# Regrouping VectorE's work in the gaps of a top-k chain: the order of weight splits and gathered dot products

## The edit

The table of strings, in which "L" is a low and "D" a dot in the order of their issue, becomes two tables of counts per gap. In each gap all lows are now issued first, then the dots. The number of lows and dots in a unit stays as it was, but for units 11 to 15 their places are others: lows per gap 3, 0, 3, 1, 3, 1, 1 become 2, 2, 2, 2, 2, 1, 1, and the dots of gaps 0, 2, 4 now stand in gaps 2, 4, 6 (in unit 15, gaps 0 and 4 become 2 and 4). In unit 10 the places are the same, and the dot is last in its gap instead of between two lows (gap 4) or ahead of one (gap 6). Units 0 to 9 issue the same work in the same order.

```diff
-UNIT_FILL = ([("L", "", "L", "", "L", "L", "")] * 2 + [("L", "L", "L", "", "L", "L", "")]
-             + [("L", "L", "L", "L", "L", "L", "")] * 7 + [("LL", "LL", "LL", "LL", "LDL", "LL", "DL")]
-             + [("LDLL", "", "LDLL", "L", "LDLL", "L", "L")] * 4 + [("LDLL", "", "LLL", "L", "LDLL", "L", "L")])
-UNIT_TAIL = ("L", "L", "L", "L", "L", "", "")
+UNIT_LOWS = ([(1, 0, 1, 0, 1, 1, 0)] * 2 + [(1, 1, 1, 0, 1, 1, 0)] + [(1, 1, 1, 1, 1, 1, 0)] * 7
+             + [(2, 2, 2, 2, 2, 2, 1)] + [(2, 2, 2, 2, 2, 1, 1)] * 5)
+UNIT_DOTS = ([(0,) * 7] * (PEER_H + 2) + [(0, 0, 0, 0, 1, 0, 1)] + [(0, 0, 1, 0, 1, 0, 1)] * 4
+             + [(0, 0, 1, 0, 1, 0, 0)])
...
-                fills = UNIT_FILL[i] if head else UNIT_TAIL
+                lows = UNIT_LOWS[i] if head else (1, 1, 1, 1, 1, 0, 0)
+                dots = UNIT_DOTS[i] if head else (0,) * 7
...
                 def fill(gap):
-                    for work in fills[gap]:
-                        if work == "L":
-                            low(1)
-                        else:
-                            dot()
+                    low(lows[gap])
+                    for _ in range(dots[gap]):
+                        dot()
                     own.sync()
```

More of the change, by code:

```diff
@@ L129 @@
 WQ_LOWS = 5
-UNIT_FILL = ([("L", "", "L", "", "L", "L", "")] * 2 + [("L", "L", "L", "", "L", "L", "")]
-             + [("L", "L", "L", "L", "L", "L", "")] * 7 + [("LL", "LL", "LL", "LL", "LDL", "LL", "DL")]
-             + [("LDLL", "", "LDLL", "L", "LDLL", "L", "L")] * 4 + [("LDLL", "", "LLL", "L", "LDLL", "L", "L")])
-UNIT_TAIL = ("L", "L", "L", "L", "L", "", "")
-assert WQ_LOWS + "".join(map("".join, UNIT_FILL)).count("L") == 2 * S_WQ - AHEAD + 2 * (HEAD_TRIPS - 1) * BODY
-assert "".join(map("".join, UNIT_FILL)).count("D") + len(DOT_PIECE) * (SPREAD_END - SPREAD0) == PAIRS
+UNIT_LOWS = ([(1, 0, 1, 0, 1, 1, 0)] * 2 + [(1, 1, 1, 0, 1, 1, 0)] + [(1, 1, 1, 1, 1, 1, 0)] * 7
+             + [(2, 2, 2, 2, 2, 2, 1)] + [(2, 2, 2, 2, 2, 1, 1)] * 5)
+UNIT_DOTS = ([(0,) * 7] * (PEER_H + 2) + [(0, 0, 0, 0, 1, 0, 1)] + [(0, 0, 1, 0, 1, 0, 1)] * 4
+             + [(0, 0, 1, 0, 1, 0, 0)])
+assert WQ_LOWS + sum(map(sum, UNIT_LOWS)) == 2 * S_WQ - AHEAD + 2 * (HEAD_TRIPS - 1) * BODY
+assert sum(map(sum, UNIT_DOTS)) + len(DOT_PIECE) * (SPREAD_END - SPREAD0) == PAIRS
 ACC_FROM, ACC_TO = 2, 119
```

## The computation

```python
def peer_ffn(x, wq, subkeys, u, v):
    q = (x @ wq).reshape(b, s, PEER_HEADS, 2, PEER_QUERY_DIM // 2)
    sc = jnp.einsum('bshtd,htkd->bshtk', q, subkeys).astype(jnp.float32)
    top_s, top_i = lax.top_k(sc, PEER_TOPK)
    cand = top_s[..., 0, :, None] + top_s[..., 1, None, :]
    best_s, best_c = lax.top_k(cand.reshape(b, s, PEER_HEADS, PEER_TOPK * PEER_TOPK), PEER_TOPK)
    ...
    idx = i1 * PEER_KEYS + i2
    gate = jax.nn.softmax(best_s, axis=-1)
    # per block of tokens
    hid = jnp.einsum('td,tkd->tk', xb, u[ib])
    act = jax.nn.gelu(hid, approximate=False) * gb
    return jnp.einsum('tk,tkd->td', act, v[ib])
```

## The kernel as it stood

| what | value |
|---|---|
| time, median of 3 | 3396.88 us (3395.96 to 3398.16) |
| profiled execution: its time, its span | 3398.16 us, 3396.4 us |
| granted TensorE clock, mean | 0.989 |
| busy: PE, DVE, ACT | 98%, 82%, 57% of the span |
| chain that ended last, by engine | PE 94%, DVE 4%, ACT 1%, DMA 1% |
| 640 to 720 us: PE's waits for lows (L1515) | 0.8 us, 2 waits, the longest 0.5 us |
| 640 to 720 us: DVE's waits for ScalarE's high halves (L529) | 4.3 us, 7 waits, the longest 1.1 us |

### Profiler output for the unedited kernel

One profiled execution on the slowest core, in us unless ns is written; L12 is line 12 of the kernel. 1 busy time (PEld: TensorE's weight loads), 2 busy tenths in 40 slices (PEclk: granted clock), 3 DMA queues, 4 the chain that ended last, 5 costly groups with the idle time before them and its releaser, 6 DMA issues.

```text
span 3396.4 us, 51704 instructions
## 1 busy us (share of the span) xinstructions
PE 3335.5 (98%) x19476; PEld 3002.8 (88%) x19476; DVE 2786.8 (82%) x3851; ACT 1927.2 (57%) x3370; POOL 482.1 (14%) x264
## 2 busy tenths in 40 slices
PE   8999999999999999999998999999999999999998
PEld 7888779999999988888887877999999998888887
DVE  4664658998999978889986746999899988888897
ACT  4555445555666655555555545555666665555555
POOL 0000000011222212223300000001122221222320
PEclk9999899999999999999999989999999999999999
DMA  6553245687999989999984334578799988999995
GB/s 255 180 180 137 86 157 186 247 342 297 343 363 360 361 319 356 360 362 376 379 310 149 118 124 156 196 273 336 291 362 360 361 338 342 352 362 364 378 378 217
DMA packets 169072, 969.02 MB, mean 285 GB/s; under 512 B 18896, under 2 KB 52688, under 8 KB 55376
## 3 DMA queue, kind: packets, MB, share of 16 engines
q1 hardware_dynamic: 132048, 698.61, 55.0%
q0 software_dynamic: 36864, 268.45, 20.8%
HBM read 951.26 MB, written 15.73 MB: 285 GB/s over the span
## 4 chain that ended last, share of the span: by engine, by line
PE 94%; DVE 4%; ACT 1%; DMA 1%; issue 0%; DVEq 0%; SPq 0%; ACTq 0%
PE ps L914 93%; DVE wl L1515 1%; PE ps L1101 0%; ACT wh L529 0%; DVE arena L1674 0%; DMA arena<-in_v,idx 0%; DVE xx L1533 0%; DVE arena L1640 0%; DMA kv_scratch<-arena 0%; DVE arena L1618 0%; DVE arena L1621 0%; DVE arena L1619 0%; ACT arena L587 0%; DMA arena<-in_memT 0%; PE ps L1136 0%
## 5 line engine op out<-in xcount | busy, mean ns | idle before, releaser
L1515 DVE TENSOR_TENSOR wl<-raw,wh 128x1024 fp32r<-128x1024 f32 x1264 | 1526.2, 1221 | 487.4 <-ACT wh L529 483.8
L914 PE MATMUL ps<-xx,wh 128*128 128x384 f32 (+1 forms) x5504 | 1711.5, 373 | 16.9 <-DVE wl L1515 10.5
L529 ACT ACTIVATE wh<-raw 128x1024 fp32r<-128x1024 f32 x1264 | 1333.6, 1057 | 619.1 <-PE ps L914 514.0
L914 PE MATMUL ps<-xx,wl 128*128 128x192 f32 (+1 forms) x5504 | 1424.0, 259 | 0.0
L914 PE MATMUL ps<-wh,act 128*128 128x512 f32 x3584 | 1191.1, 390 | 3.6 <-DVE act L1538 3.5
L914 PEld LDWEIGHTS ps<-xx,wh 128*128 128x128 f32 x5504 | 1036.1, 188 | 79.6 <-DVE wl L1515 11.3
L914 PEld LDWEIGHTS ps<-xx,wl 128*128 128x128 f32 x5504 | 1052.0, 191 | 0.5
L914 PE MATMUL ps<-wl,act 128*128 128x512 f32 x2304 | 897.7, 390 | 0.0
L914 PEld LDWEIGHTS ps<-wh,act 128*128 128x128 f32 x3584 | 673.9, 188 | 146.1 <-DVE act L1538 3.5
L914 PEld LDWEIGHTS ps<-wl,act 128*128 128x128 f32 x2304 | 433.2, 188 | 89.2
L1486 POOL DMA_INDIRECT arena<-in_v,idx x128 | 266.8, 2084 | 832.5 <-DVE arena L1850 812.8
(11 more groups left out here) (212 smaller groups left out, 1723.9 us busy)
## 6 DMA issues: line engine op xcount, KB each, us to landing
raw<-in_u SPq DMA_DIRECT2D x256, 1024.0 KB, 6.5
raw<-in_v SPq DMA_DIRECT2D x256, 1024.0 KB, 7.4
raw<-in_w SPq DMA_DIRECT2D x119, 1024.0 KB, 4.8
h_scratch<-hring SPq DMA_DIRECT2D x128, 96.0 KB, 5.5
hring<-h_scratch SPq DMA_DIRECT2D x128, 96.0 KB, 7.8
arena<-in_memT SPq DMA_DIRECT2D x4, 512.0 KB, 6.6
arena<-in_xT SPq DMA_DIRECT2D x4, 512.0 KB, 7.6
arena<-in_urows,idx POOLq DMA_INDIRECT x128
```

The lines of the kernel that those rows point to most:

```text
L529: nc.scalar.activation(wh[:, j, :], raw_piece(p), ACT.Copy).then_inc(hi_ready, 1)
L914: return nc.tensor.matmul(out, lhs, rhs, start=start, stop=stop, **kw)
L1515: v.tensor_tensor(wl[:, j, :], raw_piece(p), wh[:, j, :].bitcast(F32), ALU.subtract).then_inc(lo_ready, 1)
```

## A guess before measuring

TensorE was taken to set the pace in the `peer_u` stage, with VectorE's lows coming late; waits of 5.5 us a layer in place of 0.8 gave +9.4 us for two layers: 3406 us, between 3400 and 3412.

## Timing with the edit

Run time went up by 0.51%.

| | before | after |
|---|---|---|
| time, median | 3396.42 us (3392.41 to 3398.16) | 3411.49 us (3410.94 to 3411.82) |
| ratio | 1 | 1.0051 (95%: 1.0038 to 1.0064) |
| profiled execution: time, span | 3398.16 us, 3396.4 us | 3407.49 us, 3405.7 us |
| PE busy, PEld busy | 98%, 88% | 98%, 88% |
| chain that ended last: PE, DVE | 94%, 4% | 91%, 6% |

The kernel became slower by 15.1 us (the medians), 17 us by the ratio with 13 to 22 us as its interval. On record are 17 executions of the kernel after, from 3407.28 to 3422.43 us, and 31 of the kernel before that ran beside the experiments, from 3390.08 to 3404.78 us.

What follows compares the result with a forecast made beforehand.

Steps and rivals of the forecast that it cites:

- four borders: Borders between top-k units 11 to 15 in each layer: TensorE was to wait there, 1.35 us over the cushion each.
- TensorE sets the pace, and only the order matters: Top-k units beside `peer_u` slabs: TensorE needs 28.2 us per twelve pieces, VectorE 27.5; only order decides whether TensorE waits.
- VectorE's work in a unit: Units from 11 on: twelve lows of about 1.14 us, three dots of about 2.21, some 7.3 us of top-k work.
- The three steps, 3.66 us over TensorE's pace: Gap 4's dot to the unit's border: 4.27, 2.02 and 4.42 us between lows, that is +1.92, -0.33 and +2.07.
- Lows can't be banked: Pairs of lows between the steps can't bank more than the cushion, because ScalarE's halves aren't there yet.
- The cushion of 2.3 us: Estimate of how late a low may come: one came 2.7 us late, where TensorE waited 0.8 us in two waits.
- the first border, from unit 10 to 11: The border before the four: a loss of 0.1 us was forecast there.
- 5.5 and 0.8 were forecast: TensorE's waits per layer: 5.5 us after the change in place of 0.8 before, for two layers +9.4 us.
- Nothing gives it back: To the end of the stage TensorE is busy, so nothing later recovers the +9.4 us of two layers.

## Afterwards

### Why the direction was right and the size too small

The prediction said 3406 us, 9.4 us more than before: TensorE would wait for low halves (VectorE's subtraction that TensorE needs for each piece of weights) at four borders between top-k units per layer (a unit is one chain of top-k steps, with seven gaps in which lows and gathered dot products are put). Measured were 3411.5 us, 15.1 us more, and 15.5 us in the `peer_u` stages of the two layers by the trace.

**The cause.** The change moved one gathered dot product per unit into the last gap, so that two dots and the top-k work of the unit's border follow each other with only two lows on the way. Three pieces of weights (half a slab each) then need 10.69 us on VectorE, where TensorE takes 7.06 us for them. VectorE may fall behind by about 1.8 us, an estimate; the rest is lost, some 1.7 us at each of four borders in each layer (1.66 to 1.72), 13.5 us in all. With that one dot put into the first gap and the rest of the change kept, the stage took 1.0 us more per layer than before instead of 7.8. With only the order inside the gaps undone 2.5 us per layer were left, with only the places undone 4.5 us: neither half of the change is the cause by itself.

**TensorE sets the pace, and only the order matters: right.** Durations of dots and lows stayed (mean 2284 and 1220 ns), TensorE's granted clock was 1.00 of full speed from 640 to 800 us in both traces, and the work is the same.

VectorE's work in a unit was put at 27.5 us; its own terms (twelve lows, three dots, 7.3 us of top-k work) add up to 27.6, against TensorE's 28.2, so nothing hangs on it.

**The three steps, 3.66 us over TensorE's pace: right.** The forecast put three stretches from one low to the next one behind the other: a dot with top-k work, top-k work alone, a dot with the work of the unit's border. The chain of waits of the kernel after shows 10.69 us for what was put at 4.27 + 2.02 + 4.42 = 10.71 us.

**Lows can't be banked: right.** The forecast said that VectorE can't build up a larger lead with the lows in between, as ScalarE's high halves (the rounded weights, from which VectorE subtracts) aren't there yet. VectorE waits for ScalarE's high halves three times in a unit, at the second low of three gaps (VectorE's timeline of the kernel after; in brackets the idle time):

```profile
683.88 1.23 DVE L1515 TENSOR_TENSOR wl<-raw,wh 128x1024 fp32r<-128x1024 f32 x1 [1.22 <-ACT wh L529]
...
688.54 1.22 DVE L1515 TENSOR_TENSOR wl<-raw,wh 128x1024 fp32r<-128x1024 f32 x1 [1.03 <-ACT wh L529]
...
698.15 1.23 DVE L1515 TENSOR_TENSOR wl<-raw,wh 128x1024 fp32r<-128x1024 f32 x1 [0.31 <-ACT wh L529]
```

These 2.6 us of idle time are nearly all of the difference between VectorE's 27.6 us of work in a unit and the 30.3 us that a unit takes. All three lows belong to the second piece of a slab, whose high half ScalarE made only behind a gelu that waits for TensorE. With it made ahead of that gelu, and VectorE's order as in the change, the stage fell from 7.8 to 1.5 us over before.

**The cushion of 2.3 us: this is the step that failed.** The cushion is how much later than its earliest time a low may come before TensorE waits. It was put at 2.3 us, from a low that came 2.7 us later and from the 0.8 us of idle time that the rows of TensorE's matmuls show in two waits before, of which it took off 0.4. The wait that ended with that low was 0.54 us long by its row, and the interval between the folds around it (a fold is the one matmul that closes each slab) says that 0.84 us were lost there, so the cushion is about 1.9 us; the waits in the kernel after give about 1.8 us. Half a microsecond, but it counts twice. At a border the loss is 1.7 us instead of the 1.35 forecast. And single steps of 1.92 and 2.0 us over the pace (one dot and the top-k work behind it), which would have fitted into 2.3 us and were put at nothing, don't fit into 1.8: they cost some 0.2 us each; with the first border, from unit 10 to 11, where some 0.6 us were lost and 0.1 forecast, that makes some 2.4 us per layer. Together some 9.2 us per layer lost after and 1.4 before, a difference of 7.8 us, where 5.5 and 0.8 were forecast.

**Nothing gives it back: right.** What the two stages lost, 15.5 us, is in the medians with 15.1 us.

The Trainium skill, "Trainium Kernel Development and Optimization", section Best Practices, says to judge how far TensorE is from its limit by the share of the peak arithmetic rate that it reaches and by the busy share of its weight loads, not by that of its matmuls. The trace agrees. Over the 59 slabs of layer 0 the weight loads are busy for 277.80 of 279.03 us before and for 277.87 of 286.84 us after; that leaves 1.2 and 9.0 us without a load, close to the 1.4 and 9.2 us lost. The matmuls are listed as busy for 278.20 and 280.67 us, which hides 2.5 us of it. Over the whole span the shares stand at 88% and 98% in both traces, as 15 us are 0.4% of it.

The Trainium skill, "Perfetto Trace Analysis", section Identifying Performance Opportunities, says that a gap which comes back regularly on the engine that should be full can mean too little on-chip memory for the next tile. The gap here came back every 30.3 us; with the same ring of four pieces it went from 1.7 to 0.6 us by an earlier high half, or away by one dot moved. Whether a larger ring would do the same wasn't tried.

### What to carry to other kernels

When one engine fills another's dependent chain with pieces for a third, count not its total work but the longest run of time without a delivery, and the runs that follow each other before the lead is made up; compare them with the lead that the ring allows. Here the average had 0.6 us per unit to spare (27.6 against 28.2 us), and still each unit lost 2.1 us. Size such a lead from the interval between two fixed marks on the waiting engine or from the waits of its weight loads, not from the idle time in its rows of matmuls, and look whether the lead is cut short by something that could simply be issued earlier.

### What the runs showed of the hardware that was not expected

The idle time in a row of matmuls is less than what the wait cost: 1.45 us for 1.67 lost, 0.54 for 0.84, 0.28 for 0.53, so 0.2 to 0.3 us too little each, and at the slabs of 4.9 us it shows nothing. The first matmul behind a wait is listed with 0.44 us instead of 0.36. The weight loads show 1.69, 0.71 and 0.52 us at the same three waits, and 0.16 to 0.22 us at the slabs of 4.9 us. The profile models where a matmul ends, so the difference may lie in the rows and not in the engine; no run here tells the two apart.

The same instructions, ahead of the change, ran at a granted clock of 0.66 of full speed in the profiled execution before (364 to 384 us) and at 1.00 in the one after, where they come some 4 to 9 us earlier; TensorE waits there for 7.4 us in both, mostly for ScalarE. A group of six matmuls took 2.93 us instead of 1.56. Of the six profiled executions four show a granted clock below 1.00 from 364 to 384 us (0.57 to 0.91), among them three of the four experiments; what decides it stays open. Behind it everything came 8.6 us earlier in the kernel after (559.26 for 567.83 us at the first fold shown), more than half of the effect that was to be measured.
